# A reordered front: third x tile behind the value weights, the other half's tiles spread over the first heads, its forget blocks later with a third bank of sums

## The diff under test

The order of the steps in the front is new:

- All four value weights land before the third x tile is issued (two before). The weights that follow the value weights wait for the sixth x tile (the third before).
- The other half's last tiles (NT 10 to 16) are spread between the forget, value and query groups of the first three heads. The value groups of the other half (PV) are spread over the same groups and are evicted by ScalarE, not VectorE.
- The other half's forget blocks (PF) of heads 0 to 3 come after these three heads, between the last queries and the fourth head. They load their forget weight a second time. From there to the end of the PF part a third bank of sums is used.
- In a PF step the wait for the earlier head's `kP` comes before the third activation, not before the first.

```diff
--- before.py
+++ after.py
@@ -161,39 +161,51 @@
     put("NT", 0)
     for j in range(9):
         put("NT", j + 1)
-        if j > 0:
-            put("NA", j + 3)
+        put("NA", 2 if j == 0 else j + 3)
         put("V", 0, j)
         if j == 0:
-            put("NA", 2)
             put("NA", 3)
-        if j == 4:
+        if j == 7:
             put("I")
-    for j in range(6):
-        put("NT", j + 10)
-        if j < 5:
-            put("NA", j + 12)
-        if j < 3:
-            put_f(0, j)
-        else:
-            put("PV", 0, j - 3)
-    put("NT", 16)
-    u_from = len(dense) + 10
-    for j in range(3, 8):
-        put("PV", 0, j)
-        if j in (4, 5):
-            put_pf(0, j - 4, u_from)
-        if j >= 5:
-            put("Q", 0, j - 5)
-    for h in range(1, 4):
+
+
+    nt = 10
+    for h in range(3):
         for b in range(3):
             put_f(h, b)
-            if h > 1:
-                put("Q", h - 1, b)
-        for i in range(2):
-            put_pf(h, i, 0)
-    for b in range(3):
-        put("Q", 3, b)
+            if b < 2 and nt < 17:
+                put("NT", nt)
+                put("NA", nt + 2)
+                nt += 1
+            if 3 * h + b < 8:
+                put("PV", 0, 3 * h + b)
+        if h < 2:
+            put("Q", h, 0)
+            put("NT", nt)
+            put("NA", nt + 2)
+            nt += 1
+            put("Q", h, 1)
+            put("Q", h, 2)
+
+
+    trio = len(dense)
+    for i in range(2):
+        put_pf(0, i, 0)
+    put("Q", 2, 0)
+    put("Q", 2, 1)
+    for i in range(2):
+        put_pf(1, i, 0)
+    put("Q", 2, 2)
+    put_f(3, 0)
+    for i in range(2):
+        put_pf(2, i, 0)
+    put_f(3, 1)
+    put("Q", 3, 0)
+    for i in range(2):
+        put_pf(3, i, 0)
+    put_f(3, 2)
+    put("Q", 3, 1)
+    put("Q", 3, 2)
     u_from = len(dense) + 16
     for j in range(4):
         for i in range(2):
@@ -220,6 +232,7 @@
             after(s0 + s, "X", hb, q)
         after(s0 + seq_slots[-1] + 1, "R", hb, 8)
 
+    duo = len(dense)
     put_core(0, len(dense) + 2, [3 + 2 * q for q in range(8)] + [18, 19, 21, 22, 24, 25, 27, 28])
     for j in range(9):
         put("V", 1, j)
@@ -364,7 +377,7 @@
         if kind in ("V", "PV"):
             keys = [("V", s[1], j) for j in range(4)]
         elif kind in ("F", "PF"):
-            keys = [("F", s[1], 1 if kind == "PF" and s[1] >= 4 else 0)]
+            keys = [("F", s[1], 1 if kind == "PF" else 0)]
         elif kind == "CV":
             keys = []
         elif kind == "VM":
@@ -406,7 +419,10 @@
 
     bank_of, bank_prev, had = [], [], {}
     for i in range(len(dense)):
-        bank_of.append(i % 2 if i < three else (i - three) % 3)
+        if trio <= i < duo or i >= three:
+            bank_of.append((i - (trio if i < duo else three)) % 3)
+        else:
+            bank_of.append((i - (0 if i < trio else duo)) % 2)
         bank_prev.append(had.get(bank_of[i]))
         had[bank_of[i]] = i
 
@@ -527,7 +543,7 @@
 
     x_in = [S("x_in%d" % i) for i in range(3)]
     n_act, nx_dve, ne_dve, nt_pe = S("n_act"), S("nx_dve"), S("ne_dve"), S("nt_pe")
-    d_pe, v_act, pv_dve, f_act, q_dve, pf_act, g_act, g_dve, go_dve = S("d_pe"), S("v_act"), S("pv_dve"), S("f_act"), S("q_dve"), S("pf_act"), S("g_act"), S("g_dve"), S("go_dve")
+    d_pe, v_act, pv_act, f_act, q_dve, pf_act, g_act, g_dve, go_dve = S("d_pe"), S("v_act"), S("pv_act"), S("f_act"), S("q_dve"), S("pf_act"), S("g_act"), S("g_dve"), S("go_dve")
     c_dve, e_act, ec_act, k_dve, t_pe, t_dve = S("c_dve"), S("e_act"), S("ec_act"), S("k_dve"), S("t_pe"), S("t_dve")
     pc_dve, pw_act, pk_dve, pt_pe, pt_dve, pu_pe, pu_act = S("pc_dve"), S("pw_act"), S("pk_dve"), S("pt_pe"), S("pt_dve"), S("pu_pe"), S("pu_act")
     A_pe, m_dve, U_pe, S_act, W_dve, O_pe, R_pe, R_act, N_dve, Z_act = S("A_pe"), S("m_dve"), S("U_pe"), S("S_act"), S("W_dve"), S("O_pe"), S("R_pe"), S("R_act"), S("N_dve"), S("Z_act")
@@ -561,7 +577,7 @@
         if s[0] == "V":
             return v_act, 9 * s[1] + s[2] + 1
         if s[0] == "PV":
-            return pv_dve, 8 * s[1] + s[2] + 1
+            return pv_act, 8 * s[1] + s[2] + 1
         if s[0] == "F":
             return f_act, 4 * (3 * s[1] + s[2]) + 1
         if s[0] == "Q":
@@ -638,7 +654,11 @@
             i = d_no[s]
             if bank_prev[i] is not None:
                 e.wait_ge(*bank_free(dense[bank_prev[i]]))
-            elif i >= three:
+            if bank_of[i] == 2 and i < trio + 3:
+
+                e.wait_ge(ne_dve, 16)
+            elif bank_of[i] == 2 and three <= i < three + 3:
+
                 e.wait_ge(N_dve, 18)
             for key in uses[i]:
                 await_w(e, f_loads[key])
@@ -833,7 +853,7 @@
             elif kind == "PU":
                 h = s[1]
                 e.wait_ge(pt_dve, h + 1)
-                e.wait_ge(pv_dve, 8 * (h // 4 + 1))
+                e.wait_ge(pv_act, 8 * (h // 4 + 1))
                 e.wait_ge(ne_dve, 18)
                 if h >= 1:
                     e.wait_ge(pu_act, h)
@@ -884,6 +904,9 @@
                         e.wait_ge(N_dve, 9 * hb + n)
                     elif hb == 1:
                         e.wait_ge(N_dve, 8)
+                    else:
+
+                        e.wait_ge(*bank_free(dense[max(i for i in range(trio, duo) if bank_of[i] == 2)]))
                     for hh in range(4):
                         e.matmul(out=po[:, hh, :], lhsT=vN[hb][:, n, hv(hh)], rhs=AT[m % 2][:, hh, :], start=True, stop=False)
                         ins = e.matmul(out=po[:, hh, :], lhsT=Sb[n % 2][:, hh, :], rhs=qT[hb][:, hh, n * P:(n + 1) * P], start=False, stop=True)
@@ -942,6 +965,12 @@
             elif kind == "V":
                 e.wait_ge(d_pe, d_no[s] + 1)
                 e.activation(out=vN[s[1]][:, s[2], :], in_=dps[bank_of[d_no[s]]], func=AF.Copy).then_inc(v_act, 1)
+            elif kind == "PV":
+                e.wait_ge(d_pe, d_no[s] + 1)
+
+                if s[1] == 1:
+                    e.wait_ge(pu_pe, 4)
+                e.activation(out=vp[:, s[2], :], in_=dps[bank_of[d_no[s]]], func=AF.Copy).then_inc(pv_act, 1)
             elif kind == "F":
                 h, n = s[1], 3 * s[1] + s[2]
                 e.wait_ge(d_pe, d_no[s] + 1)
@@ -971,12 +1000,12 @@
                 n = 8 * h + 4 * i
                 c0 = 512 * i
                 e.wait_ge(d_pe, d_no[s] + 1)
-
-                e.wait_ge(pk_dve, h)
                 e.activation(out=tP, in_=dps[bank_of[d_no[s]]], func=AF.Exp).then_inc(pf_act, 1)
                 e.wait_ge(pf_act, n + 1)
                 e.activation(out=tP, in_=tP, func=AF.Ln, bias=1.0).then_inc(pf_act, 1)
                 e.wait_ge(pf_act, n + 2)
+
+                e.wait_ge(pk_dve, h)
                 e.activation(out=sP[:, c0:c0 + 512], in_=tP, func=AF.Exp, scale=-1.0).then_inc(pf_act, 1)
                 e.wait_ge(pf_act, n + 3)
                 e.activation(out=gP[:, c0:c0 + 512], in_=sP[:, c0:c0 + 512], func=AF.Ln, scale=lbc[:, 16 + h:17 + h], bias=1.0).then_inc(pf_act, 1)
@@ -1213,13 +1242,6 @@
                 e.tensor_tensor(out=dst, in0=tp[i % 2], in1=g16.to_broadcast([P, KC, P]), op=ALU.mult).then_inc(ne_dve, 1)
                 if i == 16:
                     e.tensor_tensor(out=hT[:, :, 0:TAIL], in0=tp[i % 2][:, :, P - TAIL:P], in1=g16.to_broadcast([P, KC, TAIL]), op=ALU.mult).then_inc(ne_dve, 1)
-            elif kind == "PV":
-                hb, j = s[1], s[2]
-                e.wait_ge(d_pe, d_no[s] + 1)
-
-                if hb == 1:
-                    e.wait_ge(pu_pe, 4)
-                e.tensor_copy(out=vp[:, j, :], in_=dps[bank_of[d_no[s]]]).then_inc(pv_dve, 1)
             elif kind == "C":
                 h, b = s[1], s[2]
                 n = 3 * h + b
@@ -1550,7 +1572,7 @@
         for n, i in enumerate(load_behind[-1]):
             if n == 4:
 
-                e.wait_ge(x_in[2], 16)
+                e.wait_ge(x_in[2], 32)
             load(i)
         e.wait_ge(c_in, 16)
         for s in steps:
@@ -1595,11 +1617,11 @@
             if i == 1:
                 e.dma_start(out=ident_f, in_=consts_d[:, K_IDENT:K_IDENT + P]).then_inc(ident_in, 16)
                 e.dma_start(out=cols, in_=cols_d[:, :]).then_inc(cols_in, 16)
-            if i == 6:
+            if i == 7:
                 e.dma_start(out=consts[:, P:NCONST], in_=consts_d[:, P:NCONST]).then_inc(c_in, 16)
             if i == 2:
 
-                for u in range(2):
+                for u in range(4):
                     e.wait_ge(w_sem[u], 16)
             if i >= 3:
                 e.wait_ge(nx_dve, i - 2)
```

## The computation

```python
h = rmsnorm(x, g_pre)
proj = h @ w_in                      # D_MODEL 2048 -> value, forget, query, gates, ...
...
f = lb + (1.0 - lb) * jax.nn.sigmoid(hf)
q = hq.reshape(N, L, HGRN_HEADS, HGRN_DK) * (HGRN_DK ** -0.5)
v = hi.reshape(N, L, HGRN_HEADS, HGRN_DV)
o, S_new = hgrn2_scan(q, f, v, S0)   # S_new = exp(bC) * S + (k * exp(bC - b))^T v, by chunk; k = 1 - f
...
merged = gt[:, :, 0] * pA + gt[:, :, 1] * pB + gt[:, :, 2] * pC
return merged @ w_out, new_tail, S_new
```

## The kernel as it stood

| what | before |
|---|---|
| time, median of 3 runs | 1660.03 us (1659.2 to 1729.07) |
| span of the profiled execution, slowest core (core 5) | 1656.5 us |
| spans of the 8 cores | 1639.0 to 1656.5 us |
| granted TensorE clock, mean per core | 0.986 to 0.992 |
| TensorE (PE) busy | 1561.4 us, 94% of the span |
| VectorE (DVE) busy | 639.5 us, 39% |
| ScalarE (ACT) busy | 537.3 us, 32% |
| chain that ended last, on PE | 79% |
| PE waits for a normalised x tile, 0 to 330 us | 25.8 us in 5 waits |
| PE waits for qT on VectorE, 0 to 330 us | 5.0 us in 3 waits |

### Its profile

The page is one execution under the profiler, slowest core; times in us unless marked ns, Lnnn a source line. Parts: engine busy times, 40 slices in busy tenths (PEclk is TensorE's granted clock), DMA queues, the critical chain, the costliest instruction groups (busy, mean ns, idle before and its releaser), DMA issues.

```text
span 1656.5 us, 29738 instructions; the slowest of 8 cores (1639.0 to 1656.5 us)
## 1 busy us (share of the span) xinstructions
PE 1561.4 (94%) x10436; PEld 917.0 (55%) x10436; DVE 639.5 (39%) x1120; ACT 537.3 (32%) x1115; POOL 224.0 (14%) x315
## 2 busy tenths in 40 slices
PE   3989999999896979999899999999999999999997
PEld 1544544555564557765455566666666666665443
DVE  2764433486542145545533342222222222222153
ACT  3644543473552244454323331111111111111222
POOL 1000000256343001111111000101010101101000
PEclk9999999999998999999999999999999999999999
DMA  9805131457877748878986344344444434446862
GB/s 221 273 38 90 26 64 26 91 122 149 160 146 166 155 113 149 139 139 162 174 158 107 65 96 77 60 75 64 71 69 67 72 63 76 78 80 111 172 229 102
DMA packets 94012, 186.09 MB, mean 112 GB/s; under 512 B 12304, under 2 KB 56592, under 8 KB 89104
## 3 DMA queue, kind: packets, MB, share of 16 engines
q0 software_dynamic: 39248, 116.41, 42.8%
q1 hardware_dynamic: 54624, 67.79, 13.2%
HBM read 274.67 MB, written 22.54 MB: 179 GB/s over the span
## 4 chain that ended last, share of the span: by engine, by line
PE 79%; DMA 8%; ACT 4%; DVE 4%; issue 3%; SPq 1%; POOL 0%; DVEq 0%; ACTq 0%; POOLq 0%
PE dps L633 75%; DMA hgrn_s<-S0f 3%; DMA wu<-wt 2%; DMA xr<-x 1%; DMA S0f<-shgrn 1%; DMA xt<-x 1%; DMA xm<-mem 1%; DVE fb L1233 1%; ACT xs L929 0%; PE aav L633 0%; PE asc L633 0%; PE sav L633 0%; PE tp L661 0%; SPq L1629 0%; PE ssc L788 0%
## 5 line engine op out<-in xcount | busy, mean ns | idle before, releaser
L633 PE MATMUL dps<-hT,wu 128*128 128x384 bf16 (+2 forms) x5376 | 931.0, 329 | 10.8 <-DVE qT L1259 5.0
L633 PEld LDWEIGHTS dps<-hT,wu 128*128 128x128 bf16 x5376 | 517.1, 98 | 363.9 <-issue 25.8
L1120 ACT ACTIVATE gt<-dps,cols 128x384 f32<-128x384 f32 x144 | 83.7, 581 | 464.4 <-PE dps L633 464.3
L1544 POOL DMA_DIRECT2D wu<-wt x132 | 71.5, 544 | 905.9 <-PE dps L633 840.5
L1471 DVE SCALAR_TENSOR_TENSOR tt<-gt,dps 128x384 f32<-128x384 f32 x96 | 53.2, 555 | 262.6 <-PE dps L633 262.6
L633 PE MATMUL dps<-wu,merged 128*128 128x512 bf16 x576 | 126.3, 382 | 2.0 <-DVE xr L1480 2.0
L633 PEld LDWEIGHTS dps<-wu,merged 128*128 128x128 bf16 x576 | 56.7, 99 | 71.4 <-issue 4.7
L1469 DVE SCALAR_TENSOR_TENSOR acc<-gt,dps 128x384 f32<-128x384 f32 x48 | 26.6, 555 | 145.7 <-PE dps L633 145.7
L633 PE MATMUL dps<-wu,hT 128*128 128x512 bf16 x288 | 68.0, 391 | 4.6 <-DMA wu<-wt 4.3
L633 PE MATMUL dps<-aconv,wu 128*128 128x384 bf16 x384 | 70.2, 326 | 0.0
L633 PE MATMUL dps<-ao,wu 128*128 128x384 bf16 x384 | 70.2, 326 | 0.0
(11 more groups left out here) (197 smaller groups left out, 1547.7 us busy)
## 6 DMA issues: line engine op xcount, KB each, us to landing
wu<-wt POOLq DMA_DIRECT2D x132, 512.0 KB, 6.5
wu<-w_proj POOLq DMA_DIRECT2D x48, 256.0 KB, 5.6
xt<-x SPq DMA_DIRECT2D x9, 1024.0 KB, 11.2
xr<-x SPq DMA_DIRECT2D x9, 1024.0 KB, 8.9
xt<-xprev SPq DMA_DIRECT2D x8, 1024.0 KB, 5.8
S0f<-shgrn SPq DMA_DIRECT2D x32, 256.0 KB, 4.0
hgrn_s<-S0f SPq DMA_DIRECT2D x32, 256.0 KB, 3.6
wu<-w_kv POOLq DMA_DIRECT2D x16, 512.0 KB, 7.0
```

The source lines that it names most:

```text
L633: ins = e.matmul(out=out, lhsT=l, rhs=r, start=(i == 0), stop=(i == n - 1))
L1120: e.activation(out=gt[n % 2], in_=dps[bank_of[d_no[s]]][:, 0:384], func=AF.Tanh, scale=0.5, bias=cols[:, C_BGATE + i * 16 + f:C_BGATE + i ...
L1544: e.dma_start(out=view, in_=src).then_inc(sem, 16)
```

## Measured

New time over old: 0.9913, so faster.

The kernel takes 1646.42 us (median of four runs, 1644.39 to 1648.14) against 1659.62 us before (median of four, 1657.54 to 1729.07). Some executions of a kernel are slow, here the 1729.07 us, and the ratio and everything that follows leave them out. The ratio on record is 0.9913, with a 95% interval from 0.9897 to 0.993: faster by 0.9%, within the 2% (the two medians alone are 0.8% apart).

What follows compares the result with a forecast made beforehand. The prediction took TensorE to bound the part that changes, with only its idle time to be won: 1660 us less 3 us at the start and 9 us behind VectorE and ScalarE gives 1648 us, range 1638 to 1658 us.

Steps and rivals of the forecast that it cites:

- the start: First value group waits 4.26 us for weights, then third x tile's transposes wait 4.82 us; 3 us to be won.
- the middle: TensorE's idle time behind chains of VectorE and ScalarE, from 80 to 100 and 160 to 200 us; about 9 us back.
- TensorE's own work bounds the front, and only its idle time can be won: From 40 to 300 us TensorE is nearly always busy, with the same work before and after.
- holding the third x tile behind all four value weights: At the start, holding this 1 MB tile frees about 4 us of transfer for the weights; counted as 3 us.
- the 4.82 us wait for the third tile: Wait of the third x tile's transposes after the first value group, which ends at 32.4 us; DMA engines filled at 250 GB/s.
- soon after: The held third x tile lands soon after the value weights, as the forget weights no longer compete with it.
- run back to back already: After the start, the nine value groups were said to follow each other without pauses already.
- about 9 us of 12.6 us from the chains of VectorE and ScalarE: Of TensorE's pauses behind these two engines and the longer group after a pause, 12.6 us, about 9 us come back.
- the three windows: TensorE idle 4.5 us from 80 to 100, 3.8 us from 160 to 180, 2.6 us from 180 to 200: 10.9 us.
- spreading, evictions on ScalarE, a third bank and forget blocks that are apart: Four changes to the other half's work and the banks, together to give back about 9 us of 12.6 us.
- late forget weights as the way to a slower time: Value weights hold four of six buffers through three heads; four loads 5 us late each, third tile no earlier: about 1671 us.
- a quarter to a third busy: DMA load where the four more forget weights fall; they cost nothing if they land in their 6.5 us.

## Review

### Why the prediction was right in its total, and where it was wrong

The forecast was 1648 us from 1660 us, and 1646.42 us was measured: faster by 0.9%, where the forecast had 0.7%. That the total fits is luck, as two errors cancel. The forecast had 3 us from the start and 9 us from the middle; the start lost 1.5 us and the middle gave 13.2 us.

**Nearly right: TensorE's own work bounds the front, and only its idle time can be won.** Its busy time over the kernel is 1561.0 us after and 1561.4 us before. In the middle, though, 3.0 us of the gain are not idle time but the low clock behind two pauses, of which the forecast had counted one (1.7 us).

**Wrong: holding the third x tile behind all four value weights was to save 3 us.** The weights did come 2.1 us earlier (first value group at 25.0 us for 27.1 us, mean of the cores), but the first forget group, behind the nine value groups, came 1.5 us later. With the order of the loads alone put back to that of before, it came 4.0 us earlier, at 72.5 us. The step that failed is the reading of the 4.82 us wait for the third tile as a lack of transfer. On the core where it was read (core 5) the tile had landed at 28.7 us, and ScalarE took it only at 32.99 us, behind the first value group's eviction, for which it had stood idle 13.14 us. The change also has ScalarE normalise this tile before that eviction; with the loads as before, TensorE's wait for it then fell to 0.4 us (mean of the cores).

The forecast also had the held tile land "soon after" its weights. It came 2.6 us later than with the loads put back: the DMA engines stood at 0.56 to 0.77 of their time from 20 to 30 us, against 1.01 to 1.04 before. So TensorE still waited 4.2 us for the tile, and behind that wait its granted clock from 30 to 40 us was 0.67 to 0.83 on seven cores (0.74 to 0.94 before, 1.00 on all eight with the loads put back). Nor did the nine groups "run back to back already": their other waits rose from 0.2 to 3.4 us, with the loads put back too (3.8 us).

**Undersized: about 9 us of 12.6 us from the chains of VectorE and ScalarE.** The main cause of the measured gain lies here: TensorE waits far less, nearly always for what these two engines evict and compute (12.1 us before, 2.9 us after), and it no longer runs at 1.2 GHz behind the longest of these waits (3.0 us). By that the stretch from the first forget group to the first value group of heads 4 to 7 fell from 202.9 to 189.8 us in the mean, and by 12.9 to 13.4 us on each of the eight cores. Two things were mis-sized. The idle time of the three windows that the forecast summed (10.9 us) left out waits between them (12.1 us in all), and one slow group was counted where there were two (3.0 us, not 1.7 us). Of these 15.1 us 12.2 us went, where the forecast had 9 of 12.6 us.

**Right in kind, not in form: "spreading, evictions on ScalarE, a third bank and forget blocks that are apart".** The forecast took these four as parts of one gain and did not say that they need each other. With one part put back in the changed kernel, that stretch (189.8 us) grew by 10.2 us for the order of the steps (7.9 us for the spread of the other half's tiles and value groups alone), by 6.1 us for the eviction, and by 4.9 us for the third bank. But the order alone, without the others, brought 2.4 us, and the others without the order 3.0 us: 5.4 us of 13.2 us. The order takes away the waits for the results of the chains and leaves those for a bank (12.2 us on core 0 with the order alone); eviction and bank take away those for a bank and leave those for results (9.5 us on core 5 with the old order).

**Did not come: late forget weights as the way to a slower time.** From 77 to 266 us TensorE waited for no weight, although four of the six buffers are held longer and four more weights are loaded (6.4 us to landing, 6.5 us before). That holds although the DMA engines were not a quarter to a third busy there, as the forecast had it: in the windows of 20 us from 140 to 220 us their share is 0.27 to 0.86.

### What to carry to other kernels

A wait of the bounding engine for a tile has to be followed through the engine that prepared the tile: here the tile had landed 4 us before that engine took it, as the engine stood at another step in its queue. Holding back one transfer for another can leave the DMA engines with less to do, as here (0.64 of their time for 1.02); then what was held comes late, and little or nothing is won. Where a chain of two slower engines feeds the bounding one, order, banks and the evicting engine may have to change together: here the order alone brought 2.4 us and the rest without it 3.0 us, and both together 13.2 us, as the next wait takes the place of the last.

### What the runs showed of the hardware that was not expected

The same pause does not always cost the same. With the eviction of the other half's values put back on VectorE, core 0 and core 3 made the same four pauses for it (1.44, 2.44, 1.53 and 2.46 us on core 0; 1.44, 2.44, 1.50 and 2.49 us on core 3). On core 0 each group behind them took 3.61 us; on core 3 the two behind the longer pauses took 5.30 and 5.22 us, so that its stretch was 3.3 us longer (197.9 for 194.6 us). Around the second of these groups the granted clock was 1.00 on core 0 (97.5 to 103.5 us) and 0.72 on core 3 (98 to 104 us):

```profile
97.92 3.61 PE L649 MATMUL dps<-wu,hTp 128*128 128x512 bf16 x16 [2.44 <-DVE vp L1244]
```

```profile
98.64 5.30 PE L649 MATMUL dps<-wu,hTp 128*128 128x512 bf16 x16 [2.44 <-DVE vp L1244]
```

In this kernel the stretches of the eight cores fall into steps by it: 194.6 us on the four cores without a slow group, 196.2 us on the two with one, 197.9 us on the two with two. Why one core slows behind such a pause and another does not stays open. The changed kernel, whose longest pause in the stretch is 1.1 us, took 189.75 to 189.81 us on all eight.
